# Five raw weight buffers, later constants and tokens, and another order at two heads of a hybrid decoder layer

## What was changed

The raw weight buffers in the ring go from seven to five. The small constants are loaded behind the tokens and the tokens behind all of FQ. The output gates' sigmoids get a buffer each. The order of all three engines changes at the own tiles, and at the first steps of the second pass. The functions called are not changed.

```diff
--- before.py
+++ after.py
@@ -53,7 +53,7 @@
 DOWN = [OUT1 + 3 + 2 * f for f in range(FC - 1)] + [OUT1 + 2 * FC]
 GROUPS = OUT1 + 1 + 2 * FC
 PAIRS = DT // 2
-EXTRA = 3
+EXTRA = 1
 SLOTS = PAIRS + EXTRA
 RINGED = FV
 
@@ -590,8 +590,9 @@
     cb = sb("cb", [P, P])
     v_stage, cb_t = sb("v_stage", [P, 2, BANK]), sb("cb_t", [P, P])
 
-    work, sig, normed, turned, qss, qrs = (arena.late("p_" + n, shape, dt) for n, shape, dt in (
-        ("work", [P, BANK], F32), ("sig", [P, BANK], F32), ("normed", [P, 2, BANK], F32), ("turned", [P, 2, FH, P], F32R),
+    sig = sb("sig", [P, OWN, BANK])
+    work, normed, turned, qss, qrs = (arena.late("p_" + n, shape, dt) for n, shape, dt in (
+        ("work", [P, BANK], F32), ("normed", [P, 2, BANK], F32), ("turned", [P, 2, FH, P], F32R),
         ("qss", [P, FH], F32), ("qrs", [P, FH], F32)))
 
     ff_hi, ff_ready, lb_step, lb_act = (sem(n) for n in ("ff_hi", "ff_ready", "lb_step", "lb_act"))
@@ -640,11 +641,10 @@
         tiles.load_first(sp, 1, 1)
         load_group(sp, c, inp["weights"], HQ, (2, 3))
         load_group(sp, c, inp["weights"], HG)
-        sp.dma_start(c.small[:], inp["small"]).then_inc(c.small_in, 16)
-        load_group(sp, c, inp["weights"], FQ, (0, 1))
+        load_group(sp, c, inp["weights"], FQ)
         load_tokens(0)
         load_tokens(1)
-        load_group(sp, c, inp["weights"], FQ, (2, 3))
+        sp.dma_start(c.small[:], inp["small"]).then_inc(c.small_in, 16)
         load_group(sp, c, inp["weights"], HF0)
         load_group(sp, c, inp["weights"], FK)
         tiles.load(sp, OWN)
@@ -791,22 +791,22 @@
         tiles.cut_hi(act, c, 1, 1)
         cut_hi(nc, act, c, HQ, (2, 3))
         cut_hi(nc, act, c, HG)
-        lower_bounds()
         cut_hi(nc, act, c, FQ)
         square_x(0)
         square_x(1)
         cut_hi(nc, act, c, HF0)
-        sigmoid(HG, 0, sig[:], sig_done, 0)
-        act.wait_ge(g_step, 1)
-        sigmoid(HG, 1, sig[:], sig_done, 1)
+        lower_bounds()
+        for n in range(OWN):
+            sigmoid(HG, n, sig[:, n], sig_done, n)
+        within.copy_turned(act, 0)
         square_heads(FQ, 0)
+        cut_hi(nc, act, c, FK, (0,))
         square_heads(FQ, 1)
-        cut_hi(nc, act, c, FK, (0, 1))
-        within.copy_turned(act, 0)
+        cut_hi(nc, act, c, FK, (1,))
+        within.copy_turned(act, 1)
         cut_hi(nc, act, c, FK, (2, 3))
-        within.copy_turned(act, 1)
+        copy_turn(0)
         square_x(OWN)
-        copy_turn(0)
         sigmoid(HF0, 0, within.f_tok[:, 0], f_sig, 0)
         sigmoid(HF0, 1, within.f_tok[:, 1], f_sig, 1)
         act.wait_ge(c.dve_made, 8)
@@ -865,7 +865,7 @@
         def output_gate(n):
             src = bank(HG, n)
             dve.wait_ge(sig_done, n + 1)
-            nc.vector.scalar_tensor_tensor(c.g_own[:, n], src, c.rstd[:, n:n + 1], sig[:], ALU.mult, ALU.mult).then_inc(c.acc_free, 1)
+            nc.vector.scalar_tensor_tensor(c.g_own[:, n], src, c.rstd[:, n:n + 1], sig[:, n], ALU.mult, ALU.mult).then_inc(c.acc_free, 1)
             dve.wait_ge(c.acc_free, JOB[(HG, n)] + 1)
             by_head = c.g_own[:, n].rearrange("p (h e) -> p h e", h=HH)
             nc.vector.tensor_tensor(by_head, by_head, c.hgrn_w[:].unsqueeze(1).broadcast_to([P, HH, P]), ALU.mult).then_inc(g_step, 1)
@@ -965,6 +965,10 @@
         for dst, src in ((c.ident_r, c.ident), (c.later_r, c.later), (c.beyond_r, c.beyond)):
             nc.vector.tensor_copy(dst[:], src[:]).then_inc(c.dve_made, 1)
         nc.vector.tensor_tensor(c.upto_r[:], c.ones[:], c.later[:], ALU.subtract).then_inc(c.dve_made, 1)
+        cut_lo(nc, dve, c, FQ)
+        recurrence_query(0)
+        recurrence_query(1)
+        cut_lo(nc, dve, c, HF0, (0, 1))
         dve.wait_ge(c.small_in, 16)
         nc.vector.tensor_scalar(c.qk_w[:, 0, :], c.qk_w[:, 0, :], -1.0, None, ALU.mult).then_inc(c.dve_made, 1)
         nc.vector.tensor_scalar(c.qk_w[:, 1, :], c.qk_w[:, 1, :], float(FD) ** 0.5, None, ALU.mult).then_inc(c.dve_made, 1)
@@ -972,20 +976,18 @@
         nc.vector.tensor_tensor(c.one_less[:], c.lb[:], c.lb[:], ALU.subtract).then_inc(lb_step, 1)
         nc.vector.tensor_tensor(c.ff, c.ff, c.w1[:].unsqueeze(2).broadcast_to([P, DT, FH]), ALU.mult).then_inc(c.dve_made, 1)
         dve.wait_ge(c.dve_made, 8)
-        cut_lo(nc, dve, c, FQ)
-        recurrence_query(0)
-        recurrence_query(1)
-        lower_bounds()
-        lower_bounds_left()
-        cut_lo(nc, dve, c, HF0)
+        cut_lo(nc, dve, c, HF0, (2, 3))
         output_gate(0)
         output_gate(1)
         weigh_heads(FQ, 0)
-        cut_lo(nc, dve, c, FK, (0, 1))
+        cut_lo(nc, dve, c, FK, (0,))
         norm_heads(FQ, 0)
         weigh_heads(FQ, 1)
+        cut_lo(nc, dve, c, FK, (1,))
+        norm_heads(FQ, 1)
         cut_lo(nc, dve, c, FK, (2, 3))
-        norm_heads(FQ, 1)
+        lower_bounds()
+        lower_bounds_left()
         low_turn(0)
         forget(0)
         forget(1)
@@ -1074,10 +1076,12 @@
             for k in range(PAIRS):
                 for n in range(OWN):
                     job(g, n, range(2 * k, 2 * k + 2))
-                if (g, k) == (HF0, 0):
+                if (g, k) == (FQ, 2):
                     pe.wait_ge(c.pool_made, 13)
+                    pe.wait_ge(c.acc_free, JOB[(HQ, 0)] + 1)
                     within.turn_tokens(pe, 0)
-                elif (g, k) == (HF0, 1):
+                elif (g, k) == (HF0, 0):
+                    pe.wait_ge(c.acc_free, JOB[(HQ, 1)] + 1)
                     within.turn_tokens(pe, 1)
                 elif (g, k) == (HF0, PAIRS - 1):
                     turn(0)
@@ -1604,9 +1608,9 @@
             h = s // 2
             more = 1 <= s < EARLIER - 1
             if s == 0:
-                score(0, 0, 1, 2, 3)
+                score(0, 0, 1, 2)
                 inputs(0)
-                score(0, 4, 5)
+                score(0, 3, 4, 5)
             elif s % 2 == 0:
                 score(h, 0, 1)
                 if more:
@@ -1620,8 +1624,10 @@
                 if s == BETWEEN + 1:
                     decay_between()
             else:
+                if s == 1:
+                    tiles.cut_lo(dve, SECOND + 2)
                 low_probs(h, 0, 1)
-                if more:
+                if more and s > 1:
                     tiles.cut_lo(dve, SECOND + s + 1)
                 forget(s)
                 low_probs(h, 2, 3)
@@ -1886,9 +1892,9 @@
         pe.wait_ge(c.dve_made, 7)
         for s in range(EARLIER):
             h = s // 2
-            gather(s - 2)
             if s > 2:
                 half(HF, s, 0)
+            gather(s - 2)
             if s == 0:
 
                 half(HF, 0, 1)
@@ -1900,11 +1906,11 @@
                 scores(0, 3, 4, 5)
             elif s == 1:
                 half(HI, 1, 0)
+                turn(0, 0, 1)
                 half(HI, 1, 1)
-                turn(0, 0, 1)
-                sums(0)
                 values(0, 0, 1)
                 turn(0, 2, 3)
+                sums(0)
                 half(HF, 2, 0)
                 values(0, 2, 3)
                 turn(0, 4, 5)
```

## The program it belongs to

```python
h = rms_norm(x, norm1_w)
hq, hf, hi, hg, fq, fk, fv, ff = split(h @ w_in)        # 512 columns each, ff has 8
f = lb + (1 - lb) * sigmoid(hf)                          # HGRN2: gated linear recurrence, 4 heads
S_t = diag(f_t) S_{t-1} + (1 - f_t) hi_t^T ; o_t = S_t^T (hq_t / sqrt(128))
o_a = rms_norm(o) * silu(hg)
# FoX: 8 heads of 64, normed queries and keys, cumulative log forget gates as a bias
p = softmax(rms_norm(fq) . rms_norm(fk) / 8 + c_t - c_s, causal)   # c = cumsum(log_sigmoid(ff + b))
x = x + concat(o_a, p @ fv) @ w_out
x = x + relu(rms_norm(x) @ w_up)**2 @ w_down
```

## Baseline

| what | value |
|---|---|
| median of 3 runs | 769.92 us (768.11 to 769.93) |
| profiled execution | 771.79 us, span of its slowest core 770.1 us |
| busy in the span | PE 747.8 us (97%), DVE 444.8 (58%), ACT 389.3 (51%), POOL 158.3 (21%) |
| span by core, 0 to 7 | 770.1, 768.3, 767.1, 768.1, 764.7, 761.1, 765.2, 764.4 us |
| mean granted TensorE clock | 0.976 to 0.979 on cores 0 to 3, 0.990 to 0.992 on cores 4 to 7 |
| granted clock, core 0, by 10 us from 20 to 80 us | 0.84, 0.88, 0.83, 0.88, 0.83, 1.00 |
| DMA share, the same stretches | 1.00, 1.00, 0.39, 0.97, 0.42, 0.27 |
| PE idle at L424, core 0 / 2 / 5 | 3.6 / 5.6 / 6.2 us |
| raw<-in_weights in the first 110 us | 19 loads, median 10.9 us from issue to landing |

### One profiled run, no edit

One profiled execution on the slowest core, in us unless ns is written; L12 is line 12 of the kernel. 1 busy time (PEld: TensorE's weight loads), 2 busy tenths in 40 slices (PEclk: granted clock), 3 DMA queues, 4 the chain that ended last, 5 costly groups with the idle time before them and its releaser, 6 DMA issues.

```text
span 770.1 us, 11375 instructions; the slowest of 8 cores (761.1 to 770.1 us)
## 1 busy us (share of the span) xinstructions
PE 747.8 (97%) x4415; PEld 653.6 (85%) x4415; DVE 444.8 (58%) x708; ACT 389.3 (51%) x574; POOL 158.3 (21%) x201
## 2 busy tenths in 40 slices
PE   4998999999999999999999999999999999999998
PEld 3877999898989887788888878888879899988996
DVE  3788556757575573554645455364876774644631
ACT  4656354444443264565657575657544763544430
POOL 1011437525343302132231313231300000000000
PEclk9889989999999999999999999999999899999999
DMA  8964484454445496547508150715337767556511
GB/s 236 325 200 139 112 257 137 146 142 141 135 136 151 104 291 182 151 122 220 159 20 227 34 150 29 177 40 169 105 112 195 238 224 219 167 181 189 170 61 54
DMA packets 57829, 120.32 MB, mean 156 GB/s; under 512 B 4016, under 2 KB 32944, under 8 KB 55856
## 3 DMA queue, kind: packets, MB, share of 16 engines
q1 hardware_dynamic: 57776, 119.59, 53.1%
HBM read 104.83 MB, written 14.75 MB: 155 GB/s over the span
## 4 chain that ended last, share of the span: by engine, by line
PE 83%; DVE 8%; DMA 3%; ACT 2%; issue 1%; POOL 1%; SPq 0%; DVEq 0%; ACTq 0%; POOLq 0%
PE banks L113 19%; PE banks L115 19%; PE banks L114 19%; DMA raw<-in_weights 3%; PE banks L1862 3%; PE banks L1859 3%; PE banks L1861 3%; PE banks L1760 2%; PE banks L1774 2%; PE banks L527 2%; PE banks L1781 2%; DVE w_lo L258 1%; PE banks L1727 1%; PE banks L1751 1%; PE banks L1748 1%
## 5 line engine op out<-in xcount | busy, mean ns | idle before, releaser
L113 PE MATMUL banks<-w_hi,x_hi 128*128 128x512 f32 (+1 forms) x632 | 228.5, 362 | 1.2 <-DVE x_lo L310 0.6
L115 PE MATMUL banks<-w_hi,x_lo 128*128 128x512 f32 (+1 forms) x632 | 223.7, 354 | 0.0
L114 PE MATMUL banks<-w_lo,x_hi 128*128 128x512 f32 (+1 forms) x632 | 223.4, 353 | 0.0
L113 PEld LDWEIGHTS banks<-w_hi,x_hi 128*128 128x128 f32 x632 | 121.4, 192 | 16.7 <-DVE a_v L1490 1.0
L115 PEld LDWEIGHTS banks<-w_hi,x_lo 128*128 128x128 f32 x632 | 121.0, 191 | 17.2
L114 PEld LDWEIGHTS banks<-w_lo,x_hi 128*128 128x128 f32 x632 | 121.3, 192 | 14.9
L253 DVE TENSOR_TENSOR w_lo<-raw,w_hi 128x1024 fp32r<-128x1024 f32 x48 | 56.4, 1220 | 26.8 <-ACT w_hi L238 26.6
L238 ACT CAST w_hi<-raw 128x1024 fp32r<-128x1024 f32 x48 | 48.1, 1047 | 28.7 <-PE banks L115 17.7
L305 ACT CAST x_hi<-x_raw 128x1024 fp32r<-128x1024 f32 (+1 forms) x34 | 33.8, 995 | 46.4 <-PE banks L115 38.9
L310 DVE TENSOR_TENSOR x_lo<-x_raw,x_hi 128x1024 fp32r<-128x1024 f32 (+1 forms) x34 | 48.2, 1418 | 8.7 <-ACT x_hi L305 8.7
L1284 POOL TENSOR_TENSOR a_kd<-a_key,a_kd 128x512 f32<-128x512 f32 x14 | 18.1, 1290 | 142.8 <-ACT a_kd L1331 142.8
(11 more groups left out here) (244 smaller groups left out, 1638.9 us busy)
## 6 DMA issues: line engine op xcount, KB each, us to landing
raw<-in_weights SPq DMA_DIRECT2D x95, 512.0 KB, 6.3
x_raw<-in_x_t SPq DMA_DIRECT2D x30, 512.0 KB, 5.4
p_x_tok<-in_x_tok SPq DMA_DIRECT2D x16, 512.0 KB, 6.6
keys<-p_turned SPq DMA_DIRECT2D x16, 512.0 KB, 3.8
a_cb<-gate_sums SPq DMA_DIRECT2D x8, 1024.0 KB, 7.1
kst<-keys SPq DMA_DIRECT2D x14, 512.0 KB, 6.9
r_spare<-in_weights SPq DMA_DIRECT2D x9, 512.0 KB, 13.1
values<-p_v_stage SPq DMA_DIRECT2D x16, 256.0 KB, 3.2
```

The source lines that it names most:

```text
L113: nc.tensor.matmul(out, l_hi, r_hi, start=first, stop=False)
L114: nc.tensor.matmul(out, l_hi, r_lo, start=False, stop=False)
L115: return nc.tensor.matmul(out, l_lo, r_hi, start=False, stop=last)
```

## Measured

The kernel needs nearly the same time, 0.45% less.

The changed kernel takes 765.52 us (median of 5, 765.21 to 766.55) against 768.81 us before (median of 5, 767.82 to 769.93). The ratio is 0.9955, interval 0.9943 to 0.9968: 3.5 us less, between 2.5 and 4.4. The profiled execution took 765.21 us, with a span of 763.5 us on its slowest core, core 1. In some executions cores of one die (0 to 3 or 4 to 7), or of both, run at a mean clock of 0.96 or less and take longer, and the ratios leave such executions out as far as they stand out in time.

The account below looks back on a forecast made before the run. TensorE was taken to bound the kernel, busy 747.8 of 770.1 us. Gains of 3.6 + 1.5 + 1.0 = 6.1 us, less about 1 us for the clock, left 5 us: 765.0 us, range 762.0 to 769.0.

Parts of the forecast that it names:

- 5.1 us forecast for the first pass: First pass, at the recurrence's queries: 3.6 us from TensorE's wait removed, 1.5 us from its slow restart removed.
- 1.0 us for the second pass: Second pass's head: turning earlier, values behind a projection and cutting the third tile sooner save about 1 us.
- one group of waits: Second pass's head: TensorE's short waits on the split probabilities, 1.3 us for three.
- The wait for the query copy: Before the second query transposition: copy ends near 48 us, before TensorE asks near 50 us, so 3.6 us go.
- the slow restart: TensorE after that wait, about 60.4 to 64.06 us: 3.7 us of work takes 2.2 us at the earlier pace, saving 1.5 us.
- where nothing waits: VectorE's list in the first pass: 5 us of lower-bound arithmetic moved to where it holds nothing up.
- The clock term: TensorE's granted clock of 0.83 to 0.88, 20 to 70 us: may last longer without the pause, returning about 1 us.
- priced at zero: Raw weight ring: five pairs ahead, 15 us, still cover the 11 us landing with 4 us left; cost zero.

## Looking back

### Why the sum came out right and its parts did not

The forecast was 765.0 us, in 762.0 to 769.0, and the kernel takes 765.52. Part of that is luck. The forecast took 5 us off a time before of 769.92 us, while the gain measured is 3.5 us, off 768.81 us. And its terms were wrong in opposite directions: 5.1 us forecast for the first pass, less 1 us for the clock, and 1.0 us for the second pass.

**The main cause is the second pass.** From the last state product of the first pass to the last head's transposition of probabilities TensorE needs 266.4 to 266.6 us at full clock with the old order and 263.6 to 263.8 us with the new one, on every core of every trace: 2.8 us of the 3.5 us gained. With only the second pass's new order the kernel took 0.9962 of the time before (0.9935 to 0.9989). Moving the state products behind half a projection gives 0.9 us of it; run by itself that brought the stretch to 265.6 us. It removes one wait of 0.70 us for GpSimd. The other 1.9 us are the order of steps 0 and 1, where three waits of some 0.59 us each (for the values read out, the low probabilities and the low tokens) became one of 0.56 us. That split is a difference of stretches; the order of steps 0 and 1 was not run by itself.

**The second pass was mis-sized: 1.0 us forecast, 2.8 us measured.** I counted one group of waits, 1.3 us for three on the split probabilities, and not the two of 0.6 us on the tokens and the values nor the 0.70 us on GpSimd, each a line of its own. Of the group only one wait, of 0.59 us, lay at the second pass's head; the two others, 0.7 us together, lie near 550 us and are still there after the change. A wait shown as 0.59 us also costs more than that: of two matmuls with such a wait between them one starts at 309.19 and the next at 310.18 us, 0.99 us apart, where the usual distance is 0.23 us. That is 0.76 us lost. Shown as idle time, the waits in the stretch fall by only 1.9 us.

**The wait for the query copy went as forecast.** The copy had stood in ScalarE's list behind a sigmoid held up by the single buffer. It now ends at about 50 us, and TensorE's wait of 3.6 us on the slowest core (up to 6.9 us on others) is 0.4 us on the slowest core after (0.9 us at most on others). With it went the slow restart at this place: the granted clock had been 0.59 from 60 to 64 us, and is 1.00 from 50 to 70 us now. At the first normed transposition TensorE is 9.7 us ahead.

**The step that failed is that VectorE's 5 us of lower-bound arithmetic were put "where nothing waits".** FV's low parts and the forget gates stand behind them in VectorE's list. VectorE starts the reciprocal at 65.06 us and FV's low parts at 73.75 us, while their high parts are cut from 62.75 us on. So TensorE, which is early now, idles 3.7 us at FV, runs the next 5.3 us at a granted clock of 0.50, and idles 1.4 us more for the first normed keys (1.0 to 3.7 us on the other cores). The lead of 9.7 us is 0.5 us at the second transposition of the forget gates. When the reciprocal was cut from 512 columns to 8, which takes 3.2 us out of VectorE's list (3.35 to 0.20 us), FV's wait disappeared on core 0 and was 0.5 us at most elsewhere, and that transposition came at 88.0 us in place of 91.6 and 90.6 us, in two traces with the full reciprocal. The part of the lead that was still lost went at the next wait on the same list, 3.7 us for the first normed keys on core 0. VectorE's list, not TensorE's, sets the end of this stage in the changed kernel; the 5.1 us forecast for it are 0.5 to 1.5 us by two traces, and 2.2 us (0.9 to 3.5) by the time of the first pass's changes alone.

The Trainium skill, "PSUM — Partial Sum Buffer", section "Engine vs sequencer instructions", says that the queues of ScalarE, VectorE and GpSimd are strictly first in, first out. This trace agrees: from 65.06 to 73.75 us the low parts stand 8.7 us behind other work, though their first high parts are cut from 62.75 us on.

The restart is seen in the rows: 5.3 us at 0.50 of the clock, the lower of its two levels, right after 3.73 us of idle time. The Trainium skill, "TensorE: Matmul & The Clock Gate", section "What's actually happening", calls the throttled state the default, from which activity releases the engine. That fits: an idle TensorE pays on top of its idle time, here about 2.6 us by estimate (half of 5.3). The 1.35 us of idle time that follow, for the normed keys, bring no such stretch: the granted clock is 1.00 from 80.6 to 90 us.

**The clock term was wrong too.** I took the granted clock of 0.83 to 0.88 between 20 and 60 us for something that the pause at 56 us ended and that a kernel without a pause would keep, worth 1 us. It did not belong to the kernel: in two other traces with the same first pass and the DMA engines full up to 40 us, of the kernel with the second pass's change alone and of the one with the moved state products alone, the clock was 1.00 from 20 to 50 us. The lowered clock also cost nothing. At full clock TensorE only waited longer for the copy, 6.9 us in place of 3.6 us on core 0, and the second forget transposition came at 92.2 us (mean) in place of 92.1. Nor did the smaller ring raise the clock in these runs, where it is 1.00 from 20 to 50 us with seven buffers and with five; whether it bore on the lowered clock of the first trace stays open.

**Five buffers were priced at zero, which nearly holds.** Alone they gave 1.0007 (0.9992 to 1.0023) of the time before. The changed kernel with seven took 0.9928 (0.9897 to 0.9959), and reached the second forget transposition at 90.3 us against 91.6 and 90.6 us in two traces with five. So five may cost 0.3 to 1.3 us by this mark, and some 2 us by the ratios (0.9955 with five), whose intervals overlap: the cost is not shown, and seven buffers were at least no slower.

**What stays open** is the first pass's exact share. The second pass's 2.8 us and the first pass's 2.2 us by its own time make 5.0 us, more than the 3.5 us (2.5 to 4.4) of the whole, but the first pass's interval reaches down to 0.9 us and its traces to 0.5 us. So the second pass gives most of the gain, and of the first pass it is only shown that it gives less than the 5.1 us forecast.

### What to carry to other kernels

A wait removed early in a stage is worth what is left of it at the stage's end. Before moving work to "where it is idle", follow that engine's list down to the next item that another engine needs, and place the work behind it. (No run here tried that placing; the one with the short reciprocal shows only what VectorE's work costs where it stands.) In a steady part of a kernel, add up every short wait of the bottleneck, by all releasers, and count the distance from start to start rather than the idle time shown.

### What was not expected of the hardware

The granted clock in one window differs between executions of the same work: 0.84, 0.88, 0.83 and 0.88 from 20 to 60 us in one trace of the kernel before, 1.00, 1.00, 1.00 and 0.81 in another with the same first pass (core 0 of each), at the same DMA shares of about 1.0 in the first two. The end of the stage moved by 0.1 us. A reciprocal of 128x512 values took VectorE 3.35 us, where a product of two such tiles took 0.69 us. And short stretches can be compared far more finely than times: the 263.7 us of the second pass repeat within 0.2 us over eight cores and four kernels with the same second pass, while the intervals of the ratios are 2 to 12 us wide.
